# Strassen chunks of a two-layer encoder kernel: the order of copies, splits and sums on ScalarE and VectorE

## Chip, cores, metric

One core of one Trainium2 chip. The metric is the device time of one execution in microseconds (us); lower is better.

## The reference, cut to what matters

Two layers, each a token mixer followed by a gated channel mixer, on 656 tokens (16 learned ones, 512 of a prompt, 8 x 16 of running streams) of width 1024. The change touches the channel mixer and the end of the kernel:

```python
def conv_ffn(h, p, buf):
    u = h @ p['w_ffn_up']                  # 1024 -> 2 x 2816
    a, v = u[..., :D_FF], u[..., D_FF:]
    ext = jnp.concatenate([buf.astype(a.dtype), a], axis=1)
    c = p['ffn_conv_b'] + sum(ext[:, j:j + T] * w[j] for j in range(CONV_W))
    out = (jax.nn.silu(c) * v) @ p['w_ffn_down']      # 2816 -> 1024
    ...
x = x + rmsnorm(f, p['norm_ffn_post'])
y = rmsnorm(x, p['final_norm'])            # after the last layer
```

## The kernel before, in words

Features lie on the partitions, tokens on the free axis. A tile X[128, 8, 656] holds the residual, and the tokens are halved: half a is columns 0 to 327, half b 328 to 655. Every product is made at close to float32 accuracy from two rounded parts: each 128-row block of a weight is split into whi (rounded copy, ScalarE, "highs", L1581) and wlo (the rest, VectorE subtracts, "lows", L2259), each activation likewise, and TensorE runs three matmuls of 328 columns: wlo x high, whi x high, whi x low.

The 2816 gate features are 22 chunks of 128. Chunks 0 to 2 of a layer are plain; chunks 3 to 21 each compute gate a and value v of one chunk by Strassen's scheme in seven products of 12 matmuls, in this order: B11, B21, T2, T3, T1, T4, B22 (L928). B11, T2, T1 and B22 go to one half of a PSUM tile G, B21 to the other, T3 and T4 to WA. Between them come copies that the next product waits for:

- before T2, ScalarE has copied B11's result to p1 (count 0 of "act_took"), before T1 it has copied T2's to u2 (count 1), before T4 it has copied T3's to p7 (count 2);
- before B22, VectorE has added T1's result to p7 ("dve_took").

The weights of T1 to T4 are sums of two weight blocks. DMAs that accumulate, issued by GpSimd (L731 to L760), make them: T1 in place where v's weight piece was loaded, T2 and T3 in tiles of their own, T4 from T2 onto a's piece. GpSimd issues in program order, and inside a group the sum T1 of chunk c + 1 stands ahead of the sum T4 of chunk c. SP loads a chunk's two 512 KB pieces (L651) into four slots; the pieces of chunk c + 2 wait until T4 and B22 of chunk c are split (a semaphore that the lows raise), and so do T2's and T3's first parts for their own slots.

The chunks are in six groups, (0,1), (2 to 5), (6 to 9), (10 to 13), (14 to 17), (18 to 21); after each group a pass multiplies the group's g by the down projection, eight output blocks n = 0 to 7 (L977), in three PSUM tiles in turn, so that block n waits until block n - 3 has been taken. In the first pass ScalarE takes the blocks by copying them to Y; later VectorE adds them. ScalarE also has, in the first pass, to make three roundings of sums of tokens (s_high, L1941) from tiles that VectorE sums (s_sum, L2742).

Each chunk's convolution, silu, product with v and split into high and low are done one chunk late, inside the next one ("pending"). On ScalarE a chunk runs (L1970): conv_first of the pending chunk, carry, splits due, p1, the splits due after B11, silu of the pending, halo, splits due after B21, u2, splits due after T2 (the next chunk's B11 and B21), g_high of the pending (its rounded g), p7, splits due after T1 and T4. On VectorE (L2773): lows due, conv_rest (the two other taps), lows due after B11, two steps that form half a of the gate ("ax"), times_v of the pending (L2722; in the last group ahead of it one more multiply by the norm), the lows due up to T2, g_low, the add to p7, lows, the add to u2, two steps "ax". What falls due after B11 is T4 and B22 of the same chunk (in a group's first chunk B22 alone). Engines run their own programs in order; all else is semaphores.

The end of the second layer (ScalarE L2112, VectorE from L2854): the last pass leaves half a of Y first, so that half a's norm is ready while half b is still made. VectorE adds half b's PSUM of blocks 4 to 7 into Y (ffn_out_b), ScalarE squares them, VectorE sums the squares (add_square_b), a matmul with ones sums them over partitions (norm_sum, L805), and ScalarE makes the reciprocal root for half b. In between VectorE adds half a's normed Y to X (residual(0, k, n)), and ScalarE squares X for the final norm.

Of the kernel before, what the change touches and what calls it, by code (L numbers as in the profile page):

```python
# [24 lines left out]
KD = D // P  # L25
# [82 lines left out]
def build(nc, a):  # L108
# [6 lines left out]
    with ctx:  # L115
# [1352 lines left out]
        def _(act):  # L1468
# [124 lines left out]
            for l in range(DEPTH):  # L1593
# [340 lines left out]
                def g_high(c):  # L1934

                    act.wait_ge(S("gl"), 2 * (l * KF + c) + 1)
                    if c >= G4:
                        act.wait_ge(S("down"), down_no(l, group_of(c - G4), KD - 1))
                    did(f(gh[:, c % G4, :], tmp[:, c % 2, :], ACT.Copy), "gh")
# [30 lines left out]
                def chunk(c, pending):  # L1970
# [13 lines left out]
                    did(f(p1, bank(G[s], 0), ACT.Copy), "act_took")  # L1984
                    highs(l, u0 + B11)
                    if pending is not None:
# [5 lines left out]
                    highs(l, u0 + T2)  # L1992
                    if pending is not None:
                        g_high(pending)
                    after(T3)
                    act.wait_ge(S("gl"), 2 * (l * KF + c) - 1)
                    did(f(p7[:, :], bank(WA, s), ACT.Copy), "act_took")
                    highs(l, u0 + T1)
                    highs(l, u0 + T4)

                for q, (c0, c1) in enumerate(GROUPS):
# [13 lines left out]
                    for n in range(KD):  # L2015
                        if not q:
                            act.wait_ge(S("down"), down_no(l, q, n))
                            did(f(two(Y[:, n, :]), halves(down_bank(n)), ACT.Copy), "act_took")
                        if not q and n == 3:
                            s_high(Sh[:, 0, :, :], Sf[:, 0, :, :], 18)  # L2020
                            act.wait_ge(S("tile"), t0 + T_UP + 2 * NPL)
                            for x in range(2):
                                s_high(Hh[:, 2 * x:2 * x + 2, cols_of(1)], s4_part(x), 12, -1.0)
                        if q < NQ - 1 and nk * (n + 1) % 8 == 0:
                            highs(l, u0 + nk * (n + 1) // 8 - 1)
# [85 lines left out]
                else:  # L2111
                    rstd_post_a(2 * l + 2)  # L2112
                    square(0, 0)
                    square(0, 1)
                    for n in (3, 4):
                        ffn_out_b(n)
                        scale_y(n, 1)
                    ffn_out_b(KD - 3)
                    scale_y(KD - 3, 1)
                    ffn_out_b(KD - 2)  # L2120
                    scale_y(KD - 2, 1)
                    ffn_out_b(KD - 1)
                    square(0, 2)
# [25 lines left out]
        def _(dve):  # L2149
# [173 lines left out]
            for l in range(DEPTH):  # L2323
# [438 lines left out]
                plain_a(2)  # L2762
                w_low(l, P_UP + 6)
                g_low(1)
                conv_rest(2)
                plain_v(2)
# [6 lines left out]
                def chunk(c, pending):  # L2773
# [8 lines left out]
                    if pending is not None:  # L2782
                        conv_rest(pending)
                    lows(l, u0 + B11)
                    after(B21)
# [120 lines left out]
                rest(1, 7)  # L2906

            residual(0, 0)
            residual(0, 1)
            ffn_out_b(4)  # L2910
            add_square_b(n0 + N_FFNPOST, 3)
            residual(0, 2, 2)
            add_square_b(n0 + N_FFNPOST, 4)
            ffn_out_b(KD - 3)
            residual(0, 4, 2)
            ffn_out_b(KD - 2)
            add_square_b(n0 + N_FFNPOST, KD - 3)
            residual(0, 6, 2)
            add_square_b(n0 + N_FFNPOST, KD - 2)
            ffn_out_b(KD - 1)  # L2920
            add_square_b(n0 + N_FFNPOST, KD - 1)
            dve.wait_ge(S("rstd"), n0 + N_FFNPOST + 1)
# [137 lines left out]
```

## Time and profile before

| | us |
|---|---|
| three runs: median, lowest, highest | 1894.84, 1894.76, 1895.4 |
| profiled execution, its own time | 1895.83 |
| span from first to last instruction of it | 1894.0 |
| TensorE busy | 1807.6 (95%) |
| VectorE busy | 1267.4 (67%) |
| ScalarE busy | 952.9 (50%) |
| GpSimd busy | 230.2 (12%) |

Mean granted TensorE clock is 0.985 of full speed. A line such as L799 (matmul), L1484 (ScalarE), L2166 (VectorE) is that of a helper through which most of the engine's instructions go, so the tiles tell the step: whi and wlo are splits, R on ScalarE in a chunk is a copy to p1 or u2 (they lie in the tile named R2, and digits are left out of names), p is p7, t the tiles of T2 and T3, cc the convolution, Y the down projection's output. The profile's matmul durations are modelled: one starts 0.15 us after the other, though 0.31 is shown.

### The profile page before, as it was taken

To read this page: it belongs to the slowest core of one execution; us is meant where nothing else is said; L and a number is where in the kernel's file an instruction comes from. 1 tells how busy PE (TensorE), PEld (TensorE's weight loads), DVE (VectorE), ACT (ScalarE), POOL (GpSimd) and SP (SyncE) were. 2 spreads that over 40 slices of the span, in tenths; PEclk is the share of its full clock that TensorE was granted. 3 is DMA by queue.
4 is the path that set the end of the run, shared out by engine and by line. 5 is a ranking of instruction groups with operands and counts; after the bars stand their busy time and mean duration, and the time that the engine had idled before them with its cause. 6 is when DMAs were issued, how large, how long until landed. Compare 5 with 4: busy or idle time off the path is not lost.

```text
span 1894.0 us, 31220 instructions
## 1 busy us (share of the span) xinstructions
PE 1807.6 (95%) x11636; PEld 1656.5 (87%) x11636; DVE 1267.4 (67%) x1973; ACT 952.9 (50%) x1593; POOL 230.2 (12%) x257
## 2 busy tenths in 40 slices
PE   8999999999999999999899999999998999999995
PEld 7999976598999999999799999657988999999984
DVE  5777875536775756778767778654377766757776
ACT  6444546435663544535654444554375443535355
POOL 0000023200112121111000000340001121111100
PEclk9999999999999999999999999999999999999998
DMA  5312121411556666656131122313125675666631
GB/s 183 91 58 69 63 74 45 164 39 56 126 134 152 162 153 156 146 156 156 34 108 47 58 69 73 80 56 128 57 60 145 156 162 134 159 158 164 143 74 62
DMA packets 98902, 204.03 MB, mean 108 GB/s; under 512 B 16864, under 2 KB 35680, under 8 KB 98728
## 3 DMA queue, kind: packets, MB, share of 16 engines
q1 hardware_dynamic: 63952, 144.39, 23.8%
q0 software_dynamic: 21888, 39.86, 12.8%
q10 hardware_dynamic: 12912, 17.78, 2.8%
q8 instruction: 94, 1.54, 0.3%
q14 instruction: 56, 0.46, 0.1%
HBM read 170.98 MB, written 8.65 MB: 95 GB/s over the span
## 4 chain that ended last, share of the span: by engine, by line
PE 61%; DVE 18%; ACT 9%; issue 6%; DMA 5%; POOL 1%; DVEq 0%; ACTq 0%; SPq 0%; POOLq 0%
PE G L799 38%; PE WA L799 13%; PE WB L799 8%; DVE wlo L2166 4%; DVE tmp L2166 2%; DMA wraw<-t 2%; ACT whi L1484 2%; DVE cc L2166 2%; DMA t<-in_wstream 2%; PE G L803 1%; DVE Y L2166 1%; DVE ax L2166 1%; PE WB L803 1%; ACT sq L1484 1%; DVE X L2166 1%
## 5 line engine op out<-in xcount | busy, mean ns | idle before, releaser
L799 PE MATMUL G<-Hh,wlo 128*128 128x328 f32 x1384 | 451.9, 327 | 11.8 <-DVE Hl L2166 8.2
L799 PE MATMUL G<-Hh,whi 128*128 128x328 f32 x1384 | 435.5, 315 | 0.0
L799 PE MATMUL G<-Hl,whi 128*128 128x328 f32 x1384 | 434.2, 314 | 0.0
L799 PEld LDWEIGHTS G<-Hh,wlo 128*128 128x128 f32 x1384 | 263.1, 190 | 23.1 <-DVE Hl L2166 11.8
L799 PEld LDWEIGHTS G<-Hh,whi 128*128 128x128 f32 x1384 | 263.1, 190 | 2.4 <-issue 0.6
L1484 ACT ACTIVATE whi<-wraw 128x1024 fp32r<-128x1024 f32 (+2 forms) x171 | 155.8, 911 | 213.6 <-PE G L799 117.9
L799 PEld LDWEIGHTS G<-Hl,whi 128*128 128x128 f32 x1384 | 262.7, 190 | 0.0
L2166 DVE TENSOR_TENSOR wlo<-wraw,whi 128x1024 fp32r<-128x1024 f32 (+2 forms) x171 | 177.5, 1038 | 72.7 <-ACT whi L1484 61.1
L799 PE MATMUL G<-gh,wlo 128*128 128x328 f32 x424 | 134.2, 317 | 7.1 <-DVE tmp L2166 6.2
L799 PE MATMUL G<-gh,whi 128*128 128x328 f32 x424 | 132.7, 313 | 0.0
L799 PE MATMUL G<-gl,whi 128*128 128x328 f32 x424 | 132.1, 312 | 0.0
L2166 DVE TENSOR_TENSOR wlo<-wff,whi 128x1024 fp32r<-128x1024 f32 (+1 forms) x85 | 86.0, 1012 | 40.0 <-ACT whi L1484 34.5
L1484 ACT ACTIVATE whi<-wff 128x1024 fp32r<-128x1024 f32 (+1 forms) x85 | 75.8, 892 | 55.7 <-PE WB L799 33.0
L799 PE MATMUL G<-Sh,wlo 128*128 128x328 f32 x304 | 96.1, 316 | 5.2 <-ACT R L1484 5.2
L799 PE MATMUL G<-Sl,whi 128*128 128x328 f32 x304 | 95.1, 313 | 0.0
L799 PE MATMUL G<-Sh,whi 128*128 128x328 f32 x304 | 95.0, 312 | 0.0
L2166 DVE SCALAR_TENSOR_TENSOR cc<-ax,cols,cc 128x672 f32<-128x672 f32 x88 | 80.9, 919 | 18.4 <-ACT cc L1484 16.3
L799 PE MATMUL WB<-gh,wlo 128*128 128x328 f32 x248 | 79.7, 321 | 11.8 <-ACT Y L1484 11.8
L799 PEld LDWEIGHTS G<-gh,wlo 128*128 128x128 f32 x424 | 79.8, 188 | 10.9 <-DVE tmp L2166 9.6
L799 PE MATMUL WA<-Hh,wlo 128*128 128x328 f32 x216 | 69.5, 322 | 11.4 <-ACT p L1484 11.4
L2166 DVE TENSOR_TENSOR Y<-Y,G 128x656 f32<-128x656 f32 (+1 forms) x56 | 42.9, 765 | 55.4 <-PE G L799 52.8
L799 PEld LDWEIGHTS G<-gl,whi 128*128 128x128 f32 x424 | 79.7, 188 | 0.0
(327 smaller groups left out, 4084.9 us busy)
## 6 DMA issues: line engine op xcount, KB each, us to landing
wraw<-in_wstream SPq DMA_DIRECT2D x108, 512.0 KB, 3.4
wff<-in_wstream SPq DMA_DIRECT2D x40, 512.0 KB, 4.8
t<-in_wstream SPq DMA_DIRECT2D x76, 256.0 KB, 4.7
t<-in_wstream POOLq DMA_DIRECT2D x38, 256.0 KB, 4.4
ckT<-in_ckT SPq DMA_DIRECT2D x12, 512.0 KB, 3.4
wff<-in_wstream POOLq DMA_DIRECT2D x20, 256.0 KB, 4.4
t<-wff POOLq DMA_DIRECT2D x20, 256.0 KB, 3.3
wff<-t POOLq DMA_DIRECT2D x20, 256.0 KB, 4.2
```

The costliest lines, as they stand in the source:

```text
L799: return pe.matmul(out, lhsT, rhs, start=start, stop=stop, skip_group_check=True)
L803: return pe.transpose(out, in_, ident[0:n, 0:n])
L1484: return act.activation(*args, **kw)
L2166: return kind(*args, **kw)
```

## The change

In the Strassen chunks ScalarE and VectorE no longer split T4 and B22 right after B11 resp. conv_rest; these splits come later, with the next call that has them due: on ScalarE after silu and halo, on VectorE after times_v. On ScalarE the copy to p7 comes ahead of g_high. In the first pass the roundings of sums of tokens, and the splits due in the pass, come after block 5's copy instead of block 3's. In the plain chunks VectorE runs conv_rest(2) ahead of g_low(1). At the end of the last layer the steps of half b go ahead of those of half a, on both engines.

```diff
@@ ScalarE, chunk(c, pending) @@
                     did(f(p1, bank(G[s], 0), ACT.Copy), "act_took")
-                    highs(l, u0 + B11)
                     if pending is not None:
                         silu(pending)
                     halo(c)
...
                     highs(l, u0 + T2)
-                    if pending is not None:
-                        g_high(pending)
                     after(T3)
                     act.wait_ge(S("gl"), 2 * (l * KF + c) - 1)
                     did(f(p7[:, :], bank(WA, s), ACT.Copy), "act_took")
+                    if pending is not None:
+                        g_high(pending)
                     highs(l, u0 + T1)
@@ ScalarE, passes @@
-                        if not q and n == 3:
+                        if not q and n == 5:
                             s_high(Sh[:, 0, :, :], Sf[:, 0, :, :], 18)
...
-                        if q < NQ - 1 and nk * (n + 1) % 8 == 0:
+                        if q and q < NQ - 1 and nk * (n + 1) % 8 == 0:
+                            highs(l, u0 + nk * (n + 1) // 8 - 1)
+                        if not q and n >= 5:
                             highs(l, u0 + nk * (n + 1) // 8 - 1)
@@ ScalarE, end of the last layer @@
                     rstd_post_a(2 * l + 2)
-                    square(0, 0)
-                    square(0, 1)
                     for n in (3, 4):
                         ffn_out_b(n)
                         scale_y(n, 1)
+                    square(0, 0)
                     ffn_out_b(KD - 3)
                     scale_y(KD - 3, 1)
                     ffn_out_b(KD - 2)
+                    square(0, 1)
+                    ffn_out_b(KD - 1)
                     scale_y(KD - 2, 1)
-                    ffn_out_b(KD - 1)
@@ VectorE, plain chunks @@
                 w_low(l, P_UP + 6)
+                conv_rest(2)
                 g_low(1)
-                conv_rest(2)
@@ VectorE, chunk(c, pending) @@
                     if pending is not None:
                         conv_rest(pending)
-                    lows(l, u0 + B11)
                     after(B21)
@@ VectorE, end of the last layer @@
+            ffn_out_b(4)
             residual(0, 0)
+            add_square_b(n0 + N_FFNPOST, 3)
+            ffn_out_b(KD - 3)
             residual(0, 1)
-            ffn_out_b(4)
-            add_square_b(n0 + N_FFNPOST, 3)
+            add_square_b(n0 + N_FFNPOST, 4)
+            ffn_out_b(KD - 2)
             residual(0, 2, 2)
-            add_square_b(n0 + N_FFNPOST, 4)
-            ffn_out_b(KD - 3)
+            add_square_b(n0 + N_FFNPOST, KD - 3)
+            ffn_out_b(KD - 1)
+            add_square_b(n0 + N_FFNPOST, KD - 2)
             residual(0, 4, 2)
-            ffn_out_b(KD - 2)
-            add_square_b(n0 + N_FFNPOST, KD - 3)
+            add_square_b(n0 + N_FFNPOST, KD - 1)
             residual(0, 6, 2)
-            add_square_b(n0 + N_FFNPOST, KD - 2)
-            ffn_out_b(KD - 1)
-            add_square_b(n0 + N_FFNPOST, KD - 1)
             dve.wait_ge(S("rstd"), n0 + N_FFNPOST + 1)
```

## Rows read from the trace of the kernel before

**Rows 1.** The page's part 1, span of the profiled execution.
```profile
span 1894.0 us, 31220 instructions
```
**Rows 2.** Waits of TensorE: total us, times, longest us.
```profile
PE WB L799 <- ACT Y L1484: 11.8, 2, 5.9
PE WA L799 <- ACT p L1484: 11.4, 12, 1.8
PE WA L799 <- DVE acc L2166: 9.1, 4, 7.6
...
PE G L799 <- ACT R L1484: 5.2, 6, 1.3
```
**Rows 3.** Timeline, TensorE, first pass: start, us, [idle before <- releaser].
```profile
525.33 0.64 PE L799 MATMUL WB<-gh,wlo 128*128 128x328 f32 x1 [5.87 <-ACT Y L1484]
...
532.47 0.31 PE L799 MATMUL G<-Sh,wlo 128*128 128x328 f32 x1
```
**Rows 4.** Timeline, ScalarE, first pass and chunk 3.
```profile
520.29 1.30 ACT L1484 ACTIVATE Sh<-Sf 128x1312 fp32r<-128x1312 f32 x1 [5.46 <-DVE Sf L2166]
...
524.56 0.72 ACT L1484 ACTIVATE Y<-WB 128x656 f32<-128x656 f32 x1
...
529.85 1.38 ACT L1484 ACTIVATE whi<-wff 128x512 fp32r<-128x512 f32 x2
531.35 0.45 ACT L1484 ACTIVATE R<-G 128x328 f32<-128x328 f32 x1
```
**Rows 5.** Windows: us, busy of PE, PEld, DVE, ACT, POOL, then PEclk, DMA.
```profile
525.00:529.00 4.00, 3.67 (x13) 3.67 (x14) 1.28 (x2) 1.72 (x3) 0.00 (x0) 0.50 0.22 68
1795.50:1798.50 3.00, 3.00 (x13) 3.00 (x12) 2.45 (x5) 0.90 (x2) 1.76 (x2) 0.50 0.21 51
```
**Rows 6.** The chain that ended last: start, us, four products.
```profile
1645.16 7.22 PE G L799 x48
```
**Rows 7.** Timeline, TensorE, chunks 12 (first layer) and 19 (second).
```profile
711.87 0.42 PE L799 MATMUL G<-Sh,wlo 128*128 128x328 f32 x1 [1.34 <-ACT R L1484]
...
714.47 0.42 PE L799 MATMUL WA<-Hh,wlo 128*128 128x328 f32 x1 [0.53 <-ACT p L1484]
...
1794.64 0.42 PE L799 MATMUL WA<-Hh,wlo 128*128 128x328 f32 x1 [1.81 <-ACT p L1484]
```
**Rows 8.** Timeline, ScalarE, chunk 12 of the first layer.
```profile
708.55 1.38 ACT L1484 ACTIVATE whi<-wraw 128x512 fp32r<-128x512 f32 x2 [2.96 <-DMA wraw<-t]
...
711.37 0.44 ACT L1484 ACTIVATE R<-G 128x328 f32<-128x328 f32 x1
```
**Rows 9.** Timeline, VectorE, chunk 11 of the first layer.
```profile
691.96 1.87 DVE L2166 SCALAR_TENSOR_TENSOR cc<-ax,cols,cc 128x672 f32<-128x672 f32 x2 [0.23 <-ACT cc L1484]
694.26 1.22 DVE L2166 TENSOR_TENSOR wlo<-wff,whi 128x1024 fp32r<-128x1024 f32 x1 [0.43 <-ACT whi L1484]
...
700.27 0.50 DVE L2166 TENSOR_TENSOR p<-p,G 128x328 f32<-128x328 f32 x1
```
**Rows 10.** Timeline, SP: loads of chunk 13's pieces.
```profile
695.51 0.86 SPq L651 DMA_DIRECT2D wff<-in_wstream  x2
```
**Rows 11.** Timeline, GpSimd: DMA sums (duration shown is that of the issue).
```profile
693.88 0.87 POOL L750 DMA_DIRECT2D t<-in_wstream  x1 [2.14 <-DMA t<-in_wstream]
...
702.19 0.87 POOL L736 DMA_DIRECT2D wff<-in_wstream  x1 [7.45 <-DMA wff<-in_wstream]
702.73 1.23 POOL L760 DMA_DIRECT2D wraw<-t  x1
```
**Rows 12.** The page's part 6: DMA issues, KB each, median us to landing.
```profile
wff<-in_wstream SPq DMA_DIRECT2D x40, 512.0 KB, 4.8
...
t<-in_wstream POOLq DMA_DIRECT2D x38, 256.0 KB, 4.4
```
**Rows 13.** Timeline, VectorE, end of the second layer.
```profile
1864.15 0.84 DVE L2166 TENSOR_TENSOR tmp<-Y,R 128x656 f32<-128x656 f32 x1
...
1867.69 0.50 DVE L2166 TENSOR_TENSOR acc<-acc,sq 128x328 f32<-128x328 f32 x1 [0.54 <-ACT sq L1484]
```

## Prediction

> **What bounds the kernel now.** I read the span and TensorE's waits first [rows 1, 2]. TensorE is busy for nearly all of the span, so only its waits are to be had. Four kinds are in reach of the edit: two long ones for a copy to Y, twelve for p (the copy to p7), six for R (the copy to u2 ahead of T1) and, at the end, one of 7.6 us for the sum of squares. Then I went to each place in the timelines.
>
> First pass: block 7 waits 5.87 us for block 4's copy [rows 3]. ScalarE could not make it: it stood at its rounding of a token sum, which VectorE had ready only at 520.29 [rows 4]. The clock is then at half speed, 1.2 instead of 2.4 GHz, while block 7 runs [rows 5]. Third chunk of a group (chunk 12 stands for six): ScalarE is held 2.96 us by T4's DMA sum [rows 8], and silu and u2 stand behind it, so T1 waits 1.34 and T4 another 0.53 [rows 7]. Second layer, chunk 19: T4 waits 1.81, and half clock follows [rows 5, 7]. At the end VectorE works on half a's residual ahead of half b's squares [rows 13].
>
> A product takes 7.22 / 4 = 1.80 us [rows 6].
>
> **First pass.** With the roundings after block 5, block 4 is copied in time. TensorE goes on at 525.33 - 5.87 - 0.16 (the modelled tail) = 519.3 through block 7, B11 and B21 and is at T2 at 519.3 + 3 x 1.80 = 524.7. T2 needs p1, and that is late next: ScalarE's rounding starts at 520.29 as before, since VectorE's sums don't move, and up to 524.56 nothing changes; then come blocks 6 and 7 (0.72 each), the two splits of T1 and T4 (1.38) and p1 (0.45) [rows 4], with 0.1 between them: 528.1. T2 starts at 528.2 instead of 532.47 [rows 3], 4.3 earlier. A wait of 3.5 us is left, and I expect half clock after it as after the present one; there, 36 matmuls took 532.47 - 525.33 = 7.14 instead of 5.4, so 1.7. I take 1.6, net **2.7 per layer, 5.4** for both; bounds 2.0 (VectorE's splits of T1 and T4 late by some tenths as well) to 4.3 (the clock stays up). The splits due in the pass only move with the rounding they stood behind already. Moving conv_rest(2) ahead of g_low(1) I cost at nothing: block 0's second half needs g_low(1), but block 2 needs plain_v(2), which follows both on VectorE; without that cover it would cost the two taps, 1.87 [rows 9].
>
> **Third chunks.** After T4's landing now come 1.38 of splits, silu, halo and u2, and T1 starts at 711.87, 3.3 after ScalarE takes the landed sum at 708.55 [rows 7, 8]. Afterwards only splits and u2 follow it: 1.38 + 0.1 + 0.45 + 0.07 = 2.0. But T4 lands later, because the split of T4 and B22 in the chunk before is now late, and SP's loads queue behind it. In chunk 11 VectorE ends this split at 694.26 + 1.22 = 695.48, and SP issues at once [rows 9, 10]. Afterwards it follows the two ax steps and the two of times_v (0.50 each like the add to p7, with gaps 2.2, from B21's end; without its wait and restart T1 of chunk 12 starts at 711.87 - 1.5 = 710.37, T2 of chunk 11 two products and a chunk of 12.6 before, at 694.2, and the modelled tail adds 0.16), then splits for 1.22, and ends near 697.95: 2.45 later. silu is no brake: conv_rest ends at 691.96 + 1.87 = 693.83 [rows 9]. The second load lands at 702.19, 6.7 after its issue, and GpSimd has T1's sum of chunk 13 ahead of T4's of chunk 12 [rows 11]. T3's sum ran beside these loads: issued 693.88, 4.4 us to land [rows 11, 12]. When the loads start at 697.95 it is nearly over, so I take 5.7 instead of 6.7, and T4 is there 1.45 later, at 710.0; bounds 0.35 (4.6, about the median load of 4.8 [rows 12]) and 2.45 (no load gets quicker).
>
> The Trainium skill, "DMA: Bandwidth & Descriptors", section "Anatomy of one DMA — SWDGE (gpsimd) path", fits a DMA from GpSimd as about 2.0 us plus bytes at 436 GB/s; two pieces would by this estimate land 4.4 after issue, T4 only 0.15 later, and the whole sum below would be about 20 instead of 13.9. The trace's median of 4.8 for one piece is above the page's 3.2, so the sum goes by the rows.
>
> T1 then starts at 712.0 (now 711.87), and T4, whose p7 no longer stands behind g_high, at 712.0 + 1.9 = 713.9 (now 714.47). B22 waits in its place: p7's copy ends near 713.65, g_high needs 0.75, and on VectorE g_low (0.84, the size of rows 13) and then the add to p7 (0.50) stand behind it, 716.05 with gaps. B22 starts at 716.1 instead of 714.47 + 1.9 = 716.4: 0.3 gained. In the second layer the T4 waits are nearer 1 (11.4 / 12 [rows 2]), and the same steps give 0.8. Together 3 x 0.3 + 3 x 0.8 = **3.3**; with the bounds of the landing -0.7 to 1.4 each, -4.2 to 8.4 in all.
>
> **The other chunks with a pending one**, 20 of 28: T4 has landed, so ScalarE only swaps order. VectorE's add to p7 ends at 700.77 in chunk 11 [rows 9] and would end 0.2 later, as g_low waits for the later g_high. B22's own start is 710.37 - 5 x 1.80 = 701.37 [rows 7]. The 0.4 left hide it: **0**, and -2 if that cover is 0.1 short everywhere.
>
> **Last groups** (chunks 18 to 21). VectorE has one multiply of 0.84 more per chunk and little room. Second layer: the 1.81 of chunk 19 goes, B22 gets some 0.35, and the 3.0 us at half clock [rows 5] cost 1.5 that need not recur: 3.0. Chunk 20 gives about 1.1 back, since T4's sum comes no sooner. Net 1.9. First layer: what p7 gains goes to VectorE and to the late sum, 0.3. Together **2.2**, between -0.5 and 4.5.
>
> **End.** The wait of 7.6 [rows 2] ends with the last sum of squares at 1868.2 [rows 13]. residual(0, 6, 2), two steps of 0.84 with gaps 1.9, now follows it and lies in the wait for half b's root. Before it VectorE waits for a square (0.54 in the row); with a residual's step between, two such waits go, 1.1 (an estimate from this row). **3.0**, between 1.9 and 3.2. All behind it moves along: ScalarE's squares of half a wait only for X, which is ready.
>
> **Sum:** 5.4 + 3.3 + 0 + 2.2 + 3.0 = 13.9. The profiled execution took 1895.83 (its span 1894.0 [rows 1], the rest around it), so 1881.9; it lies 1.0 above the median of 1894.84, against which the forecast is **1881**.
>
> **Rivals.** (1) Loads land soon: if they take the median 4.8, T4 comes 0.55 late, each third chunk gains about 0.9 more: 13.9 + 5.4 = 19.3, 1875.5. For it speaks rows 12, against it the 6.7 seen here. The page cited above would point there. 0.12. (2) Chunks trade waits one for one, because B22 takes what T1 and T4 had; only pass and end count: 8.4, 1886.4. 0.13. (3) The loads land the full 2.45 later: third chunks -0.7 x 6 = -4.2, T3's sum of the fourth chunk is late as well and holds ScalarE, -0.5 x 6 = -3, last groups 0: 8.4 - 7.2 = 1.2, 1893.6. For it: rows 9 to 11 show loads issued at the very split. Against: less runs beside them. 0.09. (4) Slower: as (3), and T1 then waits 2.45 + 2.0 - 1.85 = 2.6 in the third chunks (T4 lands 1.8 after T2 starts now). A wait of 1.81 was followed by half clock [rows 5, 7], so from about there on each of the eight third chunks, last groups with them, pays 1.6 more: 1.2 - 12.8 = -11.6, 1906.4. The point is a landing some 1.7 later than now; my 1.45 is under it, not far. 0.08. That the reorder does nothing where T4 had landed is in the sum as 0.
>
> **From these the numbers.** My forecast has 0.58. 0.2% is 3.8 us, about what a measurement of this kernel can tell from no change. Faster: 0.58 + 0.12 + 0.13 = 0.83; same 0.09 (3); slower 0.08 (4). The range 1874 to 1890 holds the forecast with rivals 1 and 2; its lower end adds a clock that stays up in one first pass to rival 1, its upper end has the pass at its lower bound and the 2 us of the other chunks under rival 2.
>
> **What would show it.** Right: block 7 waits for nothing, and T2 of chunk 3 waits 3 to 4 us for R, with half clock behind it; waits for p (now 11.4) nearly gone, some for VectorE's p ahead of B22 in their place; SP's loads about 2.4 later behind T2's start in chunk 11; T1's wait near 1.5 in third chunks; the sum of squares ends 3 us closer to the last matmul of the down projection. Wrong: T1 waits over 1.8 with 0.50 clock in the chunks, B22 waits in all 28 chunks, or a first pass that TensorE still leaves at the same time.

## The result and the profile after

| | before | after |
|---|---|---|
| median (lowest to highest), us | 1895.12 (1894.76 to 1895.65), 4 runs | 1880.91 (1879.73 to 1882.47), 4 runs |
| ratio after / before | | 0.9928 [0.9914, 0.9942] |
| span of the profiled execution, us | 1894.0 | 1878.2 |
| TensorE busy, us | 1807.6 | 1803.6 |

The forecast was 1881. Both kernels ran once more, beside the experiments below: there the ratio was 0.9941 [0.9927, 0.9955]. So the change is worth 11 to 14 us (0.0059 and 0.0072 of 1894.84).

The waits of TensorE in the kernel after: total us, times, longest us [answers to rows 2].

```profile
PE G L799 <- ACT R L1484: 12.9, 9, 3.7
PE G L799 <- DVE tmp L2167: 8.8, 12, 1.5
...
PE WA L799 <- DVE acc L2167: 5.6, 4, 4.1
PE G L799 <- DVE p L2167: 3.7, 14, 0.5
```

The rows "WB <- ACT Y" (11.8) and "WA <- ACT p" (11.4) are gone. In their place R has grown from 5.2 to 12.9 (7.1 of it are the two waits of chunk 3's T2 below), tmp (g of a group's last chunk, which the pass waits for) stands at 8.8, and VectorE's p is new with 14 waits. In the kernel before, the row of tmp was:

```profile
PE G L799 <- DVE tmp L2166: 6.2, 11, 1.3
```

The first pass after, timeline of ScalarE [answers to rows 4].

```profile
514.96 0.72 ACT L1484 ACTIVATE Y<-G 128x656 f32<-128x656 f32 x1 [1.07 <-PE G L799]
517.54 1.30 ACT L1484 ACTIVATE Sh<-Sf 128x1312 fp32r<-128x1312 f32 x1 [1.87 <-DVE Sf L2167]
...
523.76 1.37 ACT L1484 ACTIVATE whi<-wff 128x512 fp32r<-128x512 f32 x2
525.25 0.44 ACT L1484 ACTIVATE R<-G 128x328 f32<-128x328 f32 x1
```

TensorE there, the start of T2 of chunk 3 [answers to rows 3].

```profile
525.79 0.61 PE L799 MATMUL G<-Sh,wlo 128*128 128x328 f32 x1 [3.69 <-ACT R L1484]
```

ScalarE now waits 1.87 for the token sum instead of 5.46, since two more block copies lie in the gap. Block 7 waits for nothing, and T2 of chunk 3 waits 3.69 (3.40 in the second layer) for p1. The clock behind it, in windows (us, busy of PE, PEld, DVE, ACT, POOL, PEclk, DMA) [answers to rows 5]:

```profile
518.00:524.00 6.00, 4.10 (x28) 3.83 (x26) 4.43 (x4) 5.09 (x7) 0.00 (x0) 1.00 0.30 52
525.50:528.90 3.40, 3.11 (x11) 3.14 (x12) 2.10 (x4) 1.04 (x3) 0.86 (x1) 0.50 0.55 175
```

The granted clock is full in the first window, ahead of T2, and half (1.2 GHz) in the second, the 3.4 us from about its start.

The end, TensorE's timeline. Before:

```profile
1868.25 1.46 PE L799 MATMUL WA<-acc,ones 128*128 128x328 f32 x2 [7.64 <-DVE acc L2166]
```

After:

```profile
1848.26 0.82 PE L799 MATMUL WA<-sq,ones 128*128 128x328 f32 x2 [0.43 <-ACT sq L1484]
1853.22 1.46 PE L799 MATMUL WA<-acc,ones 128*128 128x328 f32 x2 [4.14 <-DVE acc L2167]
```

The matmul that the sum of squares feeds waited 7.64 us; it waits 4.14 now, 3.5 less, and a new wait of 0.43 for a square of X stands ahead. From the last matmul of the down projection to this one it is 9.0 us in all six traces with the old end and 6.25 in all eight with the new: 2.75 less, and it repeats within 0.05.

**Where the time went.** All these kernels run the same 11,636 matmuls in the same order, so the span can be cut at the same matmuls in each trace and the pieces compared. Differences to the trace of before in us, worked out from the starts of matmuls; "first passes" reach from block 2 of the first pass through chunk 3, "group 1" from chunk 4 into its pass, and "untouched" is all ahead of the first passes and the change of layers, where no kernel differs from before but for two steps of VectorE in the plain chunks.

| kernel | untouched | first passes | group 1 | groups 2 to 4 | last, layer 1 | last, layer 2 | end |
|---|---|---|---|---|---|---|---|
| before once more | -3.2 | 0.3 | 0.1 | 0.6 | -0.8 | 1.3 | -0.8 |
| after | -5.5 | -5.2 | 0.6 | 0.5 | 0.7 | -3.3 | -3.5 |
| after once more | -3.3 | -3.9 | 0.6 | 0.1 | 1.4 | -3.5 | -3.2 |
| pass alone | -1.6 | -5.0 | 1.5 | -1.0 | -0.4 | -1.9 | -0.8 |
| pass and end | -5.1 | -5.1 | 1.2 | 1.2 | 0.9 | -0.2 | -2.8 |
| both chunk moves | -3.4 | 0.9 | 0.6 | -1.9 | 0.7 | -3.7 | -0.7 |
| copy's move alone | -2.7 | 0.3 | 0.9 | 0.3 | 0.4 | -2.2 | -0.5 |
| silu and v alone | -2.2 | -0.3 | 1.0 | -1.3 | -0.3 | -3.3 | -0.8 |

The first row is the unedited kernel against itself: single pieces differ by up to 3.2 us with no edit. The last group of layer 2 lies between -1.9 and 1.3 in the three kernels whose edits leave the chunks alone. The first trace of before has the longest untouched stretches of all, so 15.8 us between the two first spans overstates the edit; in both traces of after, groups 1 to 4 have gained nothing, and the gain stands in the first passes, the last group of layer 2 and the end. The first trace of before has a stretch of half clock in that last group [rows 5], 1.5 us by the prediction's count; neither trace of after has one there.

### The profile page after: what moved, and what is told of

It is laid out like the page before. It is cut to its first block, busy times and chain, and to the rows that moved or that the text cites. A ratio compares the mean times of both kernels' runs of the same rounds, so it can differ in the third digit from the quotient of the medians.

```text
span 1878.2 us, 31219 instructions
## 1 busy us (share of the span) xinstructions
PE 1803.6 (96%) x11636; PEld 1650.6 (88%) x11636; DVE 1266.8 (67%) x1973; ACT 951.5 (51%) x1593; POOL 230.1 (12%) x257
## 4 chain that ended last, share of the span: by engine, by line
PE 56%; DVE 17%; ACT 11%; issue 7%; DMA 6%; POOL 1%; ACTq 0%; DVEq 0%; SPq 0%; POOLq 0%
PE G L799 35%; PE WA L799 12%; PE WB L799 7%; DVE wlo L2167 4%; DMA t<-in_wstream 3%; ACT whi L1484 3%; DVE cc L2167 2%; DVE tmp L2167 2%; PE G L803 1%; DMA wraw<-in_wstream 1%; DVE Y L2167 1%; DMA wraw<-t 1%; ACT sq L1484 1%; ACT cc L1484 1%; PE WB L803 1%
## 5 line engine op out<-in xcount | busy, mean ns | idle before, releaser
L799 PE MATMUL G<-Sh,wlo 128*128 128x328 f32 x304 | 98.1, 323 | 13.2 <-ACT R L1484 12.9
L799 PEld LDWEIGHTS G<-gh,whi 128*128 128x128 f32 x424 | 79.7, 188 | 0.0
L1484 ACT ACTIVATE cc<-ax,cols 128x672 f32<-128x672 f32 x44 | 41.8, 951 | 73.3 <-DVE ax L2167 72.2
```

What stands on the lines that cost most here:

```text
L799: return pe.matmul(out, lhsT, rhs, start=start, stop=stop, skip_group_check=True)
L1484: return act.activation(*args, **kw)
```

## The experiments

Each ratio is against runs of the kernel before on the same chip; microseconds from a ratio are its distance from 1 times 1894.84.

### The parts

The changed kernel, unedited, once more (after_again).

> The changed kernel once more, for the size of the whole and for a second trace of it. Theory R (the terms of the prediction: first pass 5.4 us, order inside the chunks 5.5 us, end 3.0 us): 13.9 us below the kernel before, 1881 us. Theory T (read from the two traces: first pass 5.5 us, end 3.5 us, order inside the chunks about 1.6 us, and the other 5 us of the first pair's difference are falls of the clock in stretches that the edit doesn't touch, which come and go from execution to execution): about 10.6 us below, 1884.5 us, if the falls in untouched stretches come back, 1881 us if the edit itself keeps them away.

Measured: 0.9941 [0.9927, 0.9955], median 1882.95 beside 1893.06: 11.2 us. The untouched stretches were 3.3 us shorter here, not 5.5, so part of the first pair's distance did come and go, as theory T said; its 10.6 and my 13.9 both lie in or at the edge of the interval (8.5 to 13.8).

The first pass alone (pass_only); the order of VectorE's plain chunks goes with it.

```diff
-                        if not q and n == 3:
+                        if not q and n == 5:
                             s_high(Sh[:, 0, :, :], Sf[:, 0, :, :], 18)
...
-                        if q < NQ - 1 and nk * (n + 1) % 8 == 0:
+                        if q and q < NQ - 1 and nk * (n + 1) % 8 == 0:
                             highs(l, u0 + nk * (n + 1) // 8 - 1)
+                        if not q and n >= 5:
+                            highs(l, u0 + nk * (n + 1) // 8 - 1)
@@ VectorE, plain chunks @@
+                conv_rest(2)
                 g_low(1)
-                conv_rest(2)
```

> The first pass's move alone (sums of tokens at column block 5, and the order of the convolution and the low half of g ahead of the chunks). Theory R: 5.4 us below the kernel before, 2.7 us a layer, 1889.7 us; the wait of 5.87 us for ScalarE ahead of block 7 gone and 3 to 4 us ahead of the next chunk's T2 in its place. Theory T says the same within 0.5 us (5.5 us), so this run prices the part and doesn't tell them apart. Rival: the wait only moves: within 1 us of before.

Measured: 0.9976 [0.9965, 0.9987], 4.5 us. The first passes give 2.3 and 2.7; group 1 behind them gives back some tenths a layer, among others a new wait of 0.65 for p ahead of T4 in layer 2's chunk 4. The rival that the wait only moves is out.

Both moves inside the chunks alone (chunks_only).

```diff
-                    highs(l, u0 + B11)
                     if pending is not None:
                         silu(pending)
...
-                    if pending is not None:
-                        g_high(pending)
                     after(T3)
                     act.wait_ge(S("gl"), 2 * (l * KF + c) - 1)
                     did(f(p7[:, :], bank(WA, s), ACT.Copy), "act_took")
+                    if pending is not None:
+                        g_high(pending)
@@ VectorE @@
-                    lows(l, u0 + B11)
                     after(B21)
```

> The two moves inside the chunks alone (silu and v ahead of the pair T4 and B22, the seventh product's copy ahead of g), the first pass and the end as before. Theory R: 5.5 us below the kernel before (third chunks 3.3, last groups 2.2), 1889.6 us. Theory T: the waits of the third chunks go and come back in the chunk behind and at the start of the pass; groups 1 to 4 stand 0 to 1 us worse, the last groups 2.6 us better: 1 to 2.5 us below, 1893 to 1894 us. Rival (the loads come 2.45 us late and T1 waits in every third chunk): above before.

Measured: 0.9979 [0.9968, 0.9989], 4.0 us (2.1 to 6.1), between the two theories, and wide enough to hold either. The table puts 3.7 in the last group of layer 2.

The change without these moves (pass_end); against the kernel after:

```diff
+                    highs(l, u0 + B11)
                     if pending is not None:
                         silu(pending)
...
+                    if pending is not None:
+                        g_high(pending)
                     after(T3)
...
-                    if pending is not None:
-                        g_high(pending)
@@ VectorE @@
+                    lows(l, u0 + B11)
                     after(B21)
```

> The change without the two moves inside the chunks: first pass and end as changed, the chunks as before. Theory R: 8.4 us below the kernel before, 1886.7 us, so 5.5 us above the changed kernel of the same call. Theory T: 9 us below, 1886 us, 1.6 us above the changed kernel, most of it in the last group of layer 2; groups 1 to 4 of both layers no worse than in the changed kernel.

Measured: 0.996 [0.9949, 0.9972], 7.6 us. Against the pass alone the end is worth 3.0 us, with 0 to 6 left open by the two intervals (the traces above say 2.75; the end was not run alone); against the changed kernel on the same chip the two moves are worth 3.6 us. The parts add up: 7.6 + 4.0 = 11.6, the whole 11.2.

The kernel before, unedited (before_control, one execution).

> The kernel before, unedited, for a second trace of it: how much the stretches differ from one execution to another with no edit at all. Theory T (falls of the clock in untouched stretches come and go): the layer transition (41.4 us in the first trace) is about 2.5 us shorter here or the last group of layer 2 (77.8 us) 1 to 2 us shorter, as in the kernels whose edits lie elsewhere; single groups differ by up to 1 us. Theory R (the edit itself changes those stretches): all stretches within 0.3 us of the first trace.

Measured: span 1891.5, 2.5 us shorter; the untouched stretches are 3.2 us shorter, the last group of layer 2 longer by 1.3. Theory R, that only the edit moves them, is out: pieces of a single trace are not good to better than this.

### Which of the two moves

Only the copy to p7 ahead of g (p7_only).

```diff
-                    if pending is not None:
-                        g_high(pending)
                     after(T3)
                     act.wait_ge(S("gl"), 2 * (l * KF + c) - 1)
                     did(f(p7[:, :], bank(WA, s), ACT.Copy), "act_took")
+                    if pending is not None:
+                        g_high(pending)
```

> Of the two moves inside the chunks only the copy into the seventh product's buffer ahead of g; silu and v stay behind the pair T4 and B22. Theory T (this copy ends TensorE's waits for p ahead of T1 in the third chunks, and its whole gain stands in the last group of layer 2): the 11.4 us of waits for p go, the waits for R ahead of T2 in the third chunks (1.3 us) stay, 2 to 3.5 us below the kernel before. Rival (the two moves only pay together, since ScalarE does its list in order and the pair's sums ahead of silu push everything behind them): within 1 us of before.

Measured: 0.9992 [0.9982, 1.0002], 1.5 us, not told from nothing (at most 3.4). That this copy carries the whole gain inside the chunks is not borne out, and the next run is clearly faster. TensorE's waits in this kernel:

```profile
PE G L799 <- DVE tmp L2166: 8.2, 12, 1.5
PE G L799 <- ACT R L1484: 6.2, 8, 2.6
PE G L799 <- DVE p L2166: 3.4, 11, 0.3
PE WA L799 <- ACT p L1484: 2.6, 6, 1.1
```

The waits for p fell from 11.4 to 2.6, and 3.4 for VectorE's p, 2.0 more for tmp and 1.0 more for R came in their place: 37 waits instead of 29.

Only silu and v ahead of the pair T4 and B22 (split_only).

```diff
-                    highs(l, u0 + B11)
                     if pending is not None:
                         silu(pending)
@@ VectorE @@
-                    lows(l, u0 + B11)
                     after(B21)
```

> Of the two moves inside the chunks only silu and v ahead of the pair T4 and B22; the copy into the seventh product's buffer stays behind g. Theory T: T2's wait in the third chunks falls by 0.7 to 1 us, the wait for p ahead of T1 takes it up behind it, so 0 to 1 us below the kernel before. Rival (the moves only pay together): within 1 us of before too, but then the other half alone is too. Rival (the pair's parts come too late for B22 without the copy's move): 1 to 3 us above before.

Measured: 0.9967 [0.9955, 0.9979], 6.3 us. No theory had this: the half that I had priced at next to nothing does by itself what both do. ScalarE's and VectorE's parts of this move were not run apart. Two of TensorE's waits in this kernel:

```profile
PE WA L799 <- ACT p L1484: 6.5, 14, 0.5
PE G L799 <- ACT R L1484: 3.8, 7, 0.9
```

Where it comes from is seen in the timelines of ScalarE and VectorE. Before, in layer 2's chunk 12 (the T4 split whose sum landed, u2's copy, and VectorE's split and product with v behind it):

```profile
1636.98 1.06 ACT L1484 ACTIVATE whi<-wraw 128x1024 fp32r<-128x1024 f32 x1 [2.80 <-DMA wraw<-t]
1638.13 1.23 DVE L2166 TENSOR_TENSOR wlo<-wraw,whi 128x1024 fp32r<-128x1024 f32 x1 [2.88 <-ACT whi L1484]
...
1639.49 0.44 ACT L1484 ACTIVATE R<-G 128x328 f32<-128x328 f32 x1
...
1641.20 0.50 DVE L2166 SCALAR_TENSOR_TENSOR tmp<-p,tmp 128x328 f32<-128x328 f32 x1
```

The same with silu and v ahead of the pair:

```profile
1635.66 0.50 DVE L2165 SCALAR_TENSOR_TENSOR tmp<-p,tmp 128x328 f32<-128x328 f32 x1
1635.82 1.06 ACT L1484 ACTIVATE whi<-wraw 128x1024 fp32r<-128x1024 f32 x1 [0.79 <-DMA wraw<-t]
...
1636.97 0.45 ACT L1484 ACTIVATE R<-G 128x328 f32<-128x328 f32 x1
1636.97 1.22 DVE L2165 TENSOR_TENSOR wlo<-wraw,whi 128x1024 fp32r<-128x1024 f32 x1 [0.81 <-ACT whi L1484]
```

Two things follow. u2 is copied 1.15 us after ScalarE takes the landed sum instead of 2.51, since silu no longer stands between; T1 waits for u2. And VectorE's product with v is done ahead of the split instead of behind it; g's rounding waits for that product. The rounding and p7's copy before, in the same chunk and in chunk 19:

```profile
1641.73 0.75 ACT L1484 ACTIVATE gh<-tmp 128x656 fp32r<-128x656 f32 x1 [0.63 <-DVE tmp L2166]
1642.60 0.44 ACT L1484 ACTIVATE p<-WA 128x328 f32<-128x328 f32 x1
...
1793.28 0.75 ACT L1484 ACTIVATE gh<-tmp 128x656 fp32r<-128x656 f32 x1 [1.53 <-DVE tmp L2166]
1794.15 0.44 ACT L1484 ACTIVATE p<-WA 128x328 f32<-128x328 f32 x1
```

The same two places after it:

```profile
1638.70 0.75 ACT L1484 ACTIVATE gh<-tmp 128x656 fp32r<-128x656 f32 x1
1639.57 0.45 ACT L1484 ACTIVATE p<-WA 128x328 f32<-128x328 f32 x1
...
1788.16 0.75 ACT L1484 ACTIVATE gh<-tmp 128x656 fp32r<-128x656 f32 x1
1789.03 0.45 ACT L1484 ACTIVATE p<-WA 128x328 f32<-128x328 f32 x1
```

Here p7's copy was late because g's rounding had itself waited, 0.63 and 1.53 us, for VectorE's product, and that product stood behind the splits of the pair. With the splits behind it, g is ready when ScalarE gets there, and p7 follows with no move of its own. T4's wait in the first place fell from 1.05 to 0.53, in chunk 19 from 1.81 to nothing of note, and the half clock behind it [rows 5] did not occur. The 0.53 that is left is the rounding's own time, which still stands ahead of the copy.

The twelve places of this kind (third chunks of groups 2 to 4, and the last groups) bear it out. Before, the rounding stood idle 0.6 us in layer 2's third chunks (T4 waited 1.04), 1.0 to 1.5 in the last groups (T4 0.4 to 1.8), and not at all in layer 1's third chunks (T4 0.53). With silu and v ahead it stands idle nowhere, and T4 waits at most 0.54.

By place, summed over both layers (idle us of TensorE in each trace), the two moves do different things:

| groups 1 to 4 | T1 | T4 | B22 | passes | last groups' T4 |
|---|---|---|---|---|---|
| before | 5.2 | 4.7 | 0 | 1.6 | 6.7 |
| copy's move alone | 5.4 | 0.7 | 1.6 | 3.0 | 1.9 |
| silu and v alone | 2.4 | 5.1 | 0 | 0.3 | 1.3 |

So T4's share of the 6.3 us is in the last groups; in groups 1 to 4 it is T1's and the passes' waits that fall, and T4's do not.

The changed kernel with the copy back behind g (no_p7); against the kernel after:

```diff
+                    if pending is not None:
+                        g_high(pending)
                     after(T3)
                     act.wait_ge(S("gl"), 2 * (l * KF + c) - 1)
                     did(f(p7[:, :], bank(WA, s), ACT.Copy), "act_took")
-                    if pending is not None:
-                        g_high(pending)
```

> The changed kernel without the move of the copy into the seventh product's buffer: first pass, end, and silu and v ahead of the pair T4 and B22. Theory S (read from the runs so far: silu and v ahead of the pair carry the whole gain inside the chunks, and the copy's move only trades T4's wait for p, 0.53 us in each third chunk, for 0.55 us at the start of the group's pass): 1 us or less from the changed kernel, ratio 0.992 to 0.995; T4's waits for p of 0.53 us in the eight third chunks are back, the waits for tmp of 0.55 us at the start of the passes of groups 1 to 4 are gone. Rival (the copy's move is worth 2 us or more once the pass and the end are changed too): 2 us or more above the changed kernel, ratio 0.995 or more.

Measured: 0.9924 [0.991, 0.9937], median 1880.06. Nothing that the runs can tell is lost without the copy's move. Its waits of TensorE bear out the trade:

```profile
PE WA L799 <- ACT p L1484: 5.3, 11, 0.5
PE G L799 <- DVE tmp L2167: 5.3, 7, 1.5
...
PE G L799 <- DVE p L2167: 0.5, 2, 0.2
```

The copy ahead of g except in the last chunk of each group (p7_not_last).

```diff
+                    last = c + 1 == GROUPS[group_of(c)][1]
-                    if pending is not None:
+                    if pending is not None and not last:
                         g_high(pending)
```

(with "and last" g_high stands ahead of the copy).

> The changed kernel with the copy ahead of g in all chunks but the last of each group, where g stays ahead. Theory S: the last chunk of a group is the one whose g the pass behind it waits for, so the waits for tmp at the start of the passes go (0.55 us, eight times) and the waits for p in the third chunks stay away: 3 to 5 us below the changed kernel, ratio 0.990 to 0.992. Rival (what T4 and the pass don't wait for is waited for elsewhere, ahead of T1 for R or ahead of B22 for p, since VectorE's load in the group is what sets its time): within 1 us of the changed kernel.

Measured: 0.9935 [0.9921, 0.9949], no better than after: the rival's number held, though not its places. The waits for tmp in the passes went, but the last chunk's T4 now waits for p instead, 0.53 for 0.53. TensorE in the pass of group 1 in the kernel after:

```profile
567.69 0.42 PE L799 MATMUL G<-gh,wlo 128*128 128x328 f32 x1 [0.53 <-DVE tmp L2167]
```

TensorE at T4 of group 2's last chunk in this kernel (other groups show the like):

```profile
641.57 0.42 PE L799 MATMUL WA<-Hh,wlo 128*128 128x328 f32 x1 [0.51 <-ACT p L1484]
```

**A ledger of waits** sums it up: TensorE's waits for p, R, tmp and VectorE's p, from the rows "PE <-" of each trace, without the two waits of the first passes (3.69 and 3.40 in after). Each wait costs more than the idle time of its row: reckoned from start to start, from the matmul ahead of a wait to the second one behind it, 0.27 us more is lost, on the mean of every trace (T1 at 793.56 in before: 0.73 idle, 1.00 lost). So the fifth column adds 0.27 for each wait.

| chunk order | kernels | idle, us | waits | with 0.27 each, us | by runs |
|---|---|---|---|---|---|
| as before | before, before once more | 22.8, 23.0 | 29, 29 | 30.6, 30.7 | |
| as before | pass alone, pass and end | 21.6, 25.5 | 30, 34 | 29.6, 34.6 | |
| copy's move alone | p7_only | 20.4 | 37 | 30.2 | -1.5 |
| both moves | after, after once more, chunks_only | 18.3, 18.8, 17.6 | 33, 34, 33 | 27.1, 27.9, 26.4 | -4.0 |
| both, but the copy not in last chunks | p7_not_last | 17.1 | 35 | 26.4 | |
| silu and v alone | split_only, no_p7 | 16.4, 15.8 | 30, 27 | 24.4, 23.0 | -6.3 |

Against the trace of before, the idle time alone would give the copy's move 2.4 us; with eight more waits it gives 0.4, nearer to its runs. With silu and v ahead, the copy's move costs some 2 us of idle time and 3 with the waits' ends. The order as before alone spreads from 21.6 to 25.5, so one trace is good to some 2 us. The runs point the same way (6.3 against 4.0 us, and 0.9924 against 0.9928 and 0.9941), but their intervals overlap: that the copy's move costs something is not shown, only that no run shows it to bring anything.

### A version that beats both

T2 of chunk 3 still waits 3.69 us. ScalarE's three roundings [rows 4] are made in one go, though only the first waits for VectorE's sum Sf; those of Hh can go at block 3, in ScalarE's idle time (new_pass: end as changed, chunks else as before).

```diff
                         if not q and n == 3:
-                            s_high(Sh[:, 0, :, :], Sf[:, 0, :, :], 18)
                             act.wait_ge(S("tile"), t0 + T_UP + 2 * NPL)
                             for x in range(2):
                                 s_high(Hh[:, 2 * x:2 * x + 2, cols_of(1)], s4_part(x), 12, -1.0)
+                        if not q and n == 6:
+                            s_high(Sh[:, 0, :, :], Sf[:, 0, :, :], 18)
+                            highs(l, u0)
@@ chunk 3: the splits due in the pass's second half @@
+                    if c > NPL:
+                        highs(l, u0 - 1)
                     after(B11)
...
+                    if c == NPL:
+                        highs(l, u0 - 1)
@@ VectorE: the low halves of Hh ahead of that of Sh, a split between them @@
+                        lows(l, u0)
+                        s_low(4, Sl[:, 0, :, :], Sf[:, 0, :, :], Sh[:, 0, :, :])
```

> First pass and end as changed, the chunks' order as before but for the first chunk behind the first pass, and a further move in the first pass: the roundings of the second half of the fifth sum of tokens (Hh) stand at column block 3 where ScalarE is idle, those of Sh at block 6, and the splits of T1 and T4 of the next chunk behind its p1. Theory T (chunk 3's T2 waits 3.4 to 3.7 us for ScalarE's roundings, and the half clock of 3.4 us behind it costs 1.6 us more): both go, 5 us a layer, 1876 us, 10 us below the kernel with pass and end changed alone. Rival (the roundings only wait for VectorE's sums of tokens at block 3, or VectorE's low halves come last): at most 2 us a layer, 1882 to 1886 us.

Measured: 0.994 [0.9927, 0.9952], 11.4 us, the rival's 1883. The first passes fell by 7.8 and 7.9 us instead of some 2.5, and group 1 behind rose by 4.2 and 4.0. Chunk 4's T2 waits 1.69, its T1 0.76, its T4 1.04. The first of these waits, followed back in the trace: the DMA sum of T3 for chunk 4 was issued at 524.33 and landed at 530.75, ScalarE's split had waited 4.39 for it, and chunk 3's convolution and chunk 4's p1 queue behind. SP's load into that slot had gone out at 521.49, when VectorE ended its half of the split that ScalarE made at block 6. ScalarE's timeline in this kernel, the two splits:

```profile
519.08 1.06 ACT L1484 ACTIVATE whi<-t 128x1024 fp32r<-128x1024 f32 x1
...
530.99 1.06 ACT L1484 ACTIVATE whi<-t 128x1024 fp32r<-128x1024 f32 x1 [4.39 <-DMA t<-in_wstream]
```

SP's load in the same kernel:

```profile
521.49 0.33 SPq L612 DMA_DIRECT2D t<-in_wstream  x1
```

GpSimd's sum, which waits for that load:

```profile
524.33 0.86 POOL L750 DMA_DIRECT2D t<-in_wstream  x1 [6.86 <-DMA t<-in_wstream]
```

So that split goes to block 4, VectorE's half ahead of Hh's, and silu and v go ahead of the pair (pass3_no_p7); with the copy's move in all chunks but each group's last it is pass3_not_last.

```diff
+                        if not q and n == 4:
+                            highs(l, u0)
                         if not q and n == 6:
                             s_high(Sh[:, 0, :, :], Sf[:, 0, :, :], 18)
-                            highs(l, u0)
@@ VectorE @@
+                        lows(l, u0)
                         for x in range(2):
                             s_low(2 + x, Hl[:, 2 * x:2 * x + 2, cols_of(1)], s4_part(x),
                                   Hh[:, 2 * x:2 * x + 2, cols_of(1)], -1.0)
-                        lows(l, u0)
```

> All together: the copy ahead of g but in the last chunk of each group, silu and v ahead of the pair, the end as changed, and the first pass as in the kernel with the new pass but with the split of the next unit at column block 4 and VectorE's half of it ahead of the low halves of Hh, so that SP's load into the third sum's buffer goes out some 3 to 5 us earlier. Theory U (the new pass gave back 3.7 of its 5.2 us a layer in the chunk behind because its weights' loads went out too late and four at once): chunk 4's waits ahead of T1 fall by 1 to 2 us, first pass and group 1 together 5.5 to 7 us a layer below before; with the rest 1874 to 1877 us, ratio 0.988 to 0.991. Rival (the loads are bounded by the rate of the transfers): first pass and group 1 stay at 3.7 us a layer below before, 1878 to 1880 us.

Measured: 0.988 [0.9867, 0.9894], median 1871.42, the lower edge of theory U by ratio; first passes 7.8 and 7.9 us lower, group 1 only 1.1 and 0.5 higher, so 6.7 and 7.4 a layer below before together.

> The fastest kernel so far without any move of the copy into the seventh product's buffer (the copy behind g in all chunks, as before): new first pass, silu and v ahead of the pair, end as changed. Theory S (the copy's place only trades one wait of 0.5 us for another): within 2 us of the kernel with the copy ahead of g but in the last chunk, 1870 to 1874 us, ratio 0.987 to 0.9895; T4's waits for p of 0.53 us stand in the eight third chunks. Rival (the copy's move is worth something once the first pass is out of the way): 2 to 4 us above it, ratio 0.990 or more.

Measured: 0.9884 [0.9866, 0.9902], 1866.62 beside 1888.18 on that chip. The two agree within their intervals, so the copy's place makes no difference that shows here either. Both lie 0.012 below 1, 22 us, some 8 to 11 beyond the change. In the last kernel ScalarE's split of T3's sum waits 1.26 for a place that TensorE frees, and for no DMA:

```profile
529.56 1.06 ACT L1484 ACTIVATE whi<-t 128x1024 fp32r<-128x1024 f32 x1 [1.26 <-PE G L799]
```

How much of the recovered 7 us in group 1 is the earlier load and how much the chunks' new order was not told apart; the load alone was not tried.

## Why the prediction was right, and where it was not

The total was right: 1881 against 1880.91; by the second set of runs (ratio 0.9941) the gain is 2.7 us less than the 13.9 of the sum. That it came within 0.1 us is luck: inside the chunks the gain is not where the sum had it. The terms:

- **First pass, 5.4 predicted, 4.5 measured** (2.5 to 6.6). The steps held: ScalarE's rounding starts where it did (517.54, and the trace of after is 2.74 ahead at the first pass: 520.28 against 520.29), T2 waits 3.69 and 3.40 for 3.5 predicted, and half clock follows. The first passes fell by 2.3 to 2.7 per layer in the six kernels that have this move, but for one layer of one of them (1.5). What I missed is small: group 1 takes back some tenths, near the lower bound of 2.0 that I had put down to VectorE's late splits. The swap of conv_rest(2) and g_low(1) cost nothing, as costed: the wait ahead of block 2 went from 0.95 to 0.81 us, in layer 2 from 1.26 to 1.06.
- **End, 3.0 predicted, 2.75 by the traces, 3.0 by the runs** (with a wide interval). VectorE's order did what was said. That ScalarE's squares of half a wait only for X, which is ready, was wrong: TensorE now waits 0.43 for one. It lies inside the 6.25 us and costs nothing by itself, since TensorE goes on to wait for VectorE's sum.
- **Chunks, 3.3 and 2.2 predicted, 4.0 measured for both together** (2.1 to 6.1, so 5.5 lies inside). The make-up does not hold. The step that failed is "T4, whose p7 no longer stands behind g_high". T4's waits do go, but B22 and the passes take them: in groups 1 to 4 the copy's move alone brought T4 from 4.7 to 0.7, B22 from 0 to 1.6 and the passes, which the sum did not have, from 1.6 to 3.0. I took the rounding of g for the obstacle; in layer 2 and the last groups it was that rounding's own idle time, 0.63 and 1.53 behind VectorE's tmp, rows that I had not read. And T1's wait, which I let stand ("now 711.87"), is what silu's move shortens. The third chunks, credited with 3.3, gave nothing net in either trace of after: the sum of rival 2 held for groups 1 to 4, though B22 took only a part. The last group of layer 2, credited with 1.9, stands 3.3 to 3.7 lower in the traces, against -1.9 to 1.3 with no edit of the chunks. Layer 1's, credited with 0.3, stands 0.7 to 1.4 higher: T1 of its chunk 20 waited for nothing before and waits 1.9 us in all three traces with both moves, T4's sum landing 3.7 us behind T2 instead of 0.1.
- **The other chunks, 0 predicted.** The cover of 0.4 us ahead of B22 all but held. Of the 14 waits for VectorE's p (3.7 us in all) three stand in such chunks (0.65 us), five in third chunks (1.1), where B22's wait was foreseen, and six in the last groups (1.9). Unpriced were the 2.6 us more for tmp in the passes. With the copy behind g, VectorE's p is back at 0.5 to 0.7. (These chunks are 16, not 20, when third chunks and last groups are counted apart; that enters only the bound of -2.)
- **T4's landing.** That SP's loads go out 2.45 later held: in chunk 11 they went out 1.40 us behind the start of T2 before, and 3.80 behind it after. That the sum comes 1.45 later, reckoned from T2's start, did not: in the six third chunks of groups 2 to 4 it came 0.15 to 2.8 later, 1.0 on the mean, two of the six outside my bounds. T1 waited 0.3 or less in five of them and 2.24 in one, where I had 1.5. In chunk 12 the load took 4.4 us instead of 6.0, and the sum landed 1.93 us behind T2 (1.77 before). In layer 2 the load of another third chunk took 6.2, the sum landed 4.3 us behind T2, and T1 waited 2.24 with half clock behind it. SP's issue in chunk 11 after [answers to rows 10]:

```profile
692.70 0.81 SPq L651 DMA_DIRECT2D wff<-in_wstream  x2
```

GpSimd's sums behind it [answers to rows 11]:

```profile
697.79 0.87 POOL L736 DMA_DIRECT2D wff<-in_wstream  x1 [7.39 <-DMA wff<-in_wstream]
698.33 1.22 POOL L760 DMA_DIRECT2D wraw<-t  x1
```

ScalarE's split of the landed sum in chunk 12 [answers to rows 8]:

```profile
703.49 1.38 ACT L1484 ACTIVATE whi<-wraw 128x512 fp32r<-128x512 f32 x2 [0.91 <-DMA wraw<-t]
```

The same split in that chunk of layer 2 (chunk 16) after:

```profile
1711.42 1.06 ACT L1484 ACTIVATE whi<-wraw 128x1024 fp32r<-128x1024 f32 x1 [3.07 <-DMA wraw<-t]
```

TensorE there, the start of T1:

```profile
1713.06 0.46 PE L799 MATMUL G<-Sh,wlo 128*128 128x328 f32 x1 [2.24 <-ACT R L1484]
```

The window behind it, columns as above:

```profile
1713.30:1716.30 3.00, 3.00 (x12) 3.00 (x12) 2.38 (x3) 2.66 (x4) 0.51 (x1) 0.50 0.75 192
```

So the slower rival's mechanism is real, a late landing and half clock behind T1's wait, in one of eight third chunks of that trace (layer 1's chunk 20 waited 1.91 at full clock; in the second trace of after it waited 1.87, and half clock followed). R's waits in the chunks come to 12.9 - 3.69 - 3.40 = 5.8 in seven places, 5.2 in six before [rows 2]: what most third chunks gain, a few lose. The Trainium skill, "DMA: Bandwidth & Descriptors", section "Anatomy of one DMA — SWDGE (gpsimd) path", gives its fit for a DMA that GpSimd issues, and I used it for two loads that SP issues: by this estimate they would land 4.4 after issue. The two cases above took 5.1 and 6.9 from the first issue to GpSimd's next sum, so the trace does not agree, and the sum by it (about 20 us in the text, 21.7 by its own steps) was too high.

## What to carry to other kernels

When a copy is late on an in-order engine, read the idle time of the instruction ahead of it before moving the copy: where this copy was latest it was held by a rounding, and the rounding by another engine's product, which stood behind splits that could come later. A move that lets one wait go should be followed to the next thing that needs the same engine; the ledger of all waits in the stretch, with their number, not the row that vanished, says what it is worth. A piece put into an engine's idle time can be worth little if loads go out late behind it, as in new_pass: look at which split frees the load's slot.

## What the runs showed that I had not expected

- With no edit, a second trace of the kernel before differed by 2.5 us in its span, 3.2 us in stretches far from the change, and the runs of that kernel on one chip spread from 1890.26 to 1898.79.
- A wait of the same length is not always followed by half clock. After T1's 1.91 at 871.92 in the kernel after, the window 872.2 to 875.2 is at full clock; after the 2.24 above it is half. In the second trace of before, T4's 1.96 at 1792.34 was followed by full clock, the 1.95 at 1807.49 by a clock of 0.63 on the mean of 3 us. I had taken 1.81 as the point.
- The second 512 KB load of chunk 13's pieces took 6.0 us in the trace of before and 4.4 in that of after, and the like load for chunk 17 of layer 2 took 6.2 in the latter, though SP issued both of the latter's 3.8 us behind T2's start: the landing, not the issue, sets T1's wait.
